# A hybrid decoder trunk: first projection tiles ahead of the norm, down transfers released by ring places, the value residual in layer 1 only

## The edit

Three things change together. First, x times the norm's gain, without the norm, is formed in a buffer of its own (`XG`, with the shift state of the samples beside it); the first three projection tiles take it, and the norm is multiplied in when VectorE copies their results (the 8 extra columns are copied as they are). The squares move to GpSimd, the sum of squares stands between the first tile and the second, and in layer 1 the scaling of x follows each block's last addition. The ring starts at place 2, so that three weight pairs are transferred ahead of the small tensors, in layer 1 already when the last down tile is done. Second, the value residual is computed in layer 1 alone, after tile 8; layer 0 copies its values on ScalarE. Third, the down transfers wait for the ring places 3 and 4 instead of for the scores, and the two first conversions stand among the score copies.

```diff
-        USES = [11, 11, 10, 9, 9]
+        USES = [10, 10, 11, 10, 9]
+        FIRST = 2
+        PLAIN = 3
...
             for l in range(DEPTH):
+                use = [0] * RINGP
+                if l:
+                    sp.wait_ge(S["dlo_done"], 4 + l * ND)
+                for n in range(3):
+                    pair((n + FIRST) % RINGP, d["wm"][l][2 * n:2 * n + 2].rearrange("s p m -> p s m"), l)
                 if l:
                     sp.wait_ge(S["arena_free"], l)
...
-                sp.wait_ge(S["sc_mm"], 12 * (l + 1))
+                for s in (3, 4):
+                    sp.wait_ge(ring_free[s], (l + 1) * USES[s] + 1)
...
-                need("mix_sq", 2 * l + 1)
-                for k in range(KD):
-                    ins = mm(bank[0][:, 0:T], ones, NSQ[:, k, :], k == 0, k == KD - 1)
-                ins.then_inc(S["mix_ss"], 1)
-                need("h_ready", l + 1)
-                need("smalls_in", 16 * NSMALL * (l + 1))
-
-                for k in range(KD):
-                    ins = mm(bank[2][0:32, 0:TS], VW1[:, k, :], hT[:, k, :], k == 0, k == KD - 1)
-                ins.then_inc(S["xv_mm"], 1)
...
-                z_tiles(0, 20)
+                need("xg_ready", l + 1)
+                need("extra_in", 32 * l + 16)
+                z_tiles(0, 1, src=XG)
+                need("mix_sq", 2 * l + 1)
+                for k in range(KD):
+                    ins = mm(bank[3][:, 0:T], ones, NSQ[:, k, :], k == 0, k == KD - 1)
+                ins.then_inc(S["mix_ss"], 1)
+                z_tiles(1, PLAIN, src=XG)
+                need("h_ready", l + 1)
+                need("smalls_in", 16 * NSMALL * (l + 1))
+                z_tiles(PLAIN, 8)
+                if l:
+                    for k in range(KD):
+                        ins = mm(bank[2][0:32, 0:TS], VW1[:, k, :], hT[:, k, :], k == 0, k == KD - 1)
+                    ins.then_inc(S["xv_mm"], 1)
+                z_tiles(8, 20)
...
-                for n in range(16):
+                for n in range(4 * len(lora)):
...
-                for n in range(2):
-                    down_hi(n, n, n, 0, n4)
+                for n in range(12):
+                    tc, m = n // 4, P if n < 8 else DEC
+                    need("sc_mm", l * 12 + n + 1)
+                    f(SC[tc][0:m, (n % 4) * 4:(n % 4) * 4 + 4].rearrange("p a b -> p (a b)"),
+                      bank[4 + n % 2][0:m, :], ACT.Copy).then_inc(S["sc_evac"], 1)
+                    if n in (3, 7):
+                        down_hi(n // 4, n // 4, n // 4, 0, n4)
...
+                need("mix_std", 2 * l + 1)
+                step(dve.reciprocal(NRM[:], NRM[:]))
+                plain_out(0)
+                done(tt(hT[:, :, 0:T], XG[:, :, 0:T], rows(NRM[:], KD), ALU.mult), "h_ready", l + 1)
+                for c in range(1, PLAIN):
+                    plain_out(c)
...
-                need("lora_evac", l * 16 + 12)
-                step(ts(VG, VG, par(l, "on"), ALU.mult))
-                step(ts(V1[:], V1[:], par(l, "on"), ALU.mult))
-                for j in range(NW):
-                    ins = stt(V1[:, j], V[:, j], par(l, "off"), V1[:, j], ALU.mult, ALU.add)
-                step(ins)
-                step(tt(KK, V1[:], V, ALU.subtract))
-                step(tt(KK, KK, VG, ALU.mult))
-                step(tt(V, V, KK, ALU.add))
+                if l:
+                    need("lora_evac", l * 12 + 12)
+                    step(tt(KK, V1[:], V, ALU.subtract))
+                    step(tt(KK, KK, VG, ALU.mult))
+                    step(tt(V, V, KK, ALU.add))
+                else:
+                    need("lora_evac", 8)
...
+                for k in range(KD + 1):
+                    if k < KD:
+                        gather(2 * NGRP - 1, (k,), 0)
+                    if k and l + 1 < DEPTH:
+                        need("out_evac", added + k)
+                        ins = scaled(l + 1, k - 1)
...
             for l in range(DEPTH):
+
+                for k in range(KD):
+                    if l:
+                        pool.wait_ge(S["out_evac"], 4 + (l * 2 * NGRP - 1) * KD + k + 1)
+                    ins = pool.tensor_tensor(NSQ[:, k, :], xT[:, k, :], xT[:, k, :], ALU.mult)
+                ins.then_inc(S["mix_sq"], 1)
```

More of the change, by code:

```diff
@@ L230, in build @@
         NSQ = at(WORK, KD, T)
+        XG = at(WORK + KD * T, KD, TS)
         mixer_memory.close()
@@ L295, in build @@
         RAWD, RAWU = 6, 0
-        names = """par_in smalls_in lb_in lb_exp mix_sq mix_ss mix_std h_ready z_mm z_evac xv_mm
+        names = """par_in smalls_in xg_ready lb_exp mix_sq mix_ss mix_std h_ready z_mm z_evac xv_mm
             xv_evac zs_ready lora_in lora_mm lora_evac decay_in decay_out kk_sq kk_ss kk_std prep_done bon_done
@@ L355, in _ @@
             sp.dma_start(xT[:], d["x"]).then_inc(S["par_in"], 16)
-            for dst, src in ((CP[:], d["cp"]), (PAR[:], d["par"]), (COM[:], d["com"])):
+            for dst, src in ((PAR[:], d["par"]), (CP[:], d["cp"]), (COM[:], d["com"])):
                 sp.dma_start(dst, src).then_inc(S["par_in"], 16)
             use = [0] * RINGP
+            def shift_state(l):
+                sp.dma_start(XG[:, :, T:TS], d["sh"][l]).then_inc(S["extra_in"], 16)
+            shift_state(0)
             def pair(slot, src, l, n=2, i=0):
@@ L373, in _ @@
                     sp.dma_start(dst, src).then_inc(S["smalls_in"], 16)
-                use = [0] * RINGP
                 wm = d["wm"][l]
@@ L381, in rtiles @@
                     return wm[bass.ds(i * step + (base + off), n)].rearrange("s p m -> p s m")
-                with sp.Fori(0, 3) as i:
-                    for s in range(RINGP):
-                        pair(s, rtiles(0, i, 10, 2 * s, 2), l, i=i)
-                use = [3] * RINGP
[L387 to L392, removed]
+                for n in range(3, RINGP):
+                    pair((n + FIRST) % RINGP, tiles(2 * n, 2), l)
+                use = [1] * RINGP
+                with sp.Fori(0, 2) as i:
+                    for n in range(RINGP):
+                        pair((n + FIRST) % RINGP, rtiles(2 * RINGP, i, 2 * RINGP, 2 * n, 2), l, i=i)
+                use = [3] * RINGP
+                for n in range(3 * RINGP, 37):
+                    s = (n + FIRST) % RINGP
+                    pair(s, tiles(2 * n, 2), l)
                     use[s] += 1
@@ L467, in _ @@
                 sp.dma_start(ACTS[:, HALF - EXTRA:HALF, :], XD).then_inc(S["extra_in"], 16)
+                if l + 1 < DEPTH:
+                    sp.wait_ge(S["extra_in"], 32 * (l + 1))
+                    sp.wait_ge(S["pre_mm"], 2 + (l + 1) * NK)
+                    shift_state(l + 1)
                 for g in range(NGRP + 2, NGRP + 14):
@@ L510, in _, with z_tiles @@
                 use = [0] * RINGP
-                need("mix_sq", 2 * l + 1)
-                for k in range(KD):
-                    ins = mm(bank[0][:, 0:T], ones, NSQ[:, k, :], k == 0, k == KD - 1)
-                ins.then_inc(S["mix_ss"], 1)
-                need("h_ready", l + 1)
-                need("smalls_in", 16 * NSMALL * (l + 1))
-                for k in range(KD):
-                    ins = mm(bank[2][0:32, 0:TS], VW1[:, k, :], hT[:, k, :], k == 0, k == KD - 1)
-                ins.then_inc(S["xv_mm"], 1)
-                def z_tiles(first, end, at=0):
+                def z_tiles(first, end, at=0, src=hT):
                     for c in range(first, end):
-                        slot = c // 2 % RINGP
+                        slot = (c // 2 + FIRST) % RINGP
                         if c % 2 == 0:
@@ L529, in z_tiles @@
                         need("z_evac", l * 38 + c + 1)
-                        proj(bank[at + c % 2][:, 0:TS], 2 * slot + c % 2, hT, TS).then_inc(S["z_mm"], 1)
+                        proj(bank[at + c % 2][:, 0:TS], 2 * slot + c % 2, src, TS).then_inc(S["z_mm"], 1)
                         if c % 2:
@@ L533, in z_tiles @@
                             use[slot] += 1
-                z_tiles(0, 20)
-                need("lora_in", 3 * (l + 1))
-                need("zs_ready", 2 * (l + 1))
-                lora = [(W2A2[0:64], LW[0:64]), (W2A2[64:128], LW[64:128]), (VW2[0:32], XVS[0:32]), (G2, SGX)]
-                for n in range(16):
+                need("xg_ready", l + 1)
[14 more added lines that the diff above has]
+                z_tiles(8, 20)
+                need("lora_in", 3 * (l + 1))
+                need("zs_ready", l + 1)
+                lora = [(W2A2[0:64], LW[0:64]), (W2A2[64:128], LW[64:128]), (G2, SGX)]
+                if l:
+                    lora.insert(2, (VW2[0:32], XVS[0:32]))
+                for n in range(4 * len(lora)):
                     if n >= 4:
-                        need("lora_evac", l * 16 + n - 3)
+                        need("lora_evac", l * 12 + n - 3)
                     w, x = lora[n // 4]
@@ L545, in _ @@
                 z_tiles(20, 22)
-                need("lora_evac", l * 16 + 16)
+                need("lora_evac", l * 12 + 4 * len(lora))
```

(97 more changed lines are left out.)

## What the kernel has to compute

```python
h = rmsnorm(x, p["norm_mix_g"])                    # x * rsqrt(mean(x*x) + eps) * g
z_r, z_h, z_s, z_g = jnp.split(h @ p["w_in"], IN_SPLITS, axis=-1)
z_r = token_shift(z_r, h_prev @ p["w_in"][:, :RWKV_COLS], p["shift_mu"])
r, k, v, xw, xa, xg = jnp.split(z_r, RWKV_SPLITS, axis=-1)
if vres is None:                                   # layer 0
    v_first = v
else:                                              # layer 1
    w1, mu, w2, v0 = vres
    xv = token_shift(h @ w1, h_prev @ w1, mu)
    v = v + (v_first - v) * jax.nn.sigmoid(v0 + xv @ w2)
...
x = x + y                                          # merged branches
x = x + peer_ffn(rmsnorm(x, p["norm_ffn_g"]), ...) # PEER: queries, scores, top-k, all experts' down and up
```

## Baseline

| | |
|---|---|
| median of 3 runs | 2914.13 us (2911.62 to 2917.84) |
| profiled execution, own time | 2910.13 us |
| its span | 2908.2 us |
| PE busy, share of the span | 2733.0 us, 94% |
| DVE / ACT / POOL busy | 1810.6 / 1124.2 / 1021.8 us |
| chain that ended last: PE, issue, DVE, POOL | 67%, 10%, 10%, 10% |
| mean granted TensorE clock | 0.976 |
| PE waiting for DVE arena L1391 | 64.6 us, 21 times |
| PE waiting for DVE hT L1399 | 12.7 us, 4 times |
| PE waiting for ACT DHL L1009 | 10.5 us, 2 times |

### Its profile

One profiled execution on the slowest core, in us unless ns is written; L12 is line 12 of the kernel. 1 busy time (PEld: TensorE's weight loads), 2 busy tenths in 40 slices (PEclk: granted clock), 3 DMA queues, 4 the chain that ended last, 5 costly groups with the idle time before them and its releaser, 6 DMA issues.

```text
span 2908.2 us, 55197 instructions
## 1 busy us (share of the span) xinstructions
PE 2733.0 (94%) x20638; PEld 2523.1 (87%) x20638; DVE 1810.6 (62%) x3331; ACT 1124.2 (39%) x1746; POOL 1021.8 (35%) x428
## 2 busy tenths in 40 slices
PE   7989999999998999999988999999999989999998
PEld 5777777889997999999966877778999979999997
DVE  1564463289688455688817636623995974556887
ACT  1312330344487444444303123203444864444443
POOL 0000010468822666444300001103888036654432
PEclk9999999999999999999999999999999999999999
DMA  5322223255545666455452223232555355664553
GB/s 182 115 76 88 91 90 131 86 175 169 172 148 201 200 197 202 167 210 195 153 176 78 91 73 105 91 130 102 171 172 174 141 213 199 202 202 158 221 181 116
DMA packets 145452, 439.48 MB, mean 151 GB/s; under 512 B 62066, under 2 KB 63602, under 8 KB 127028
## 3 DMA queue, kind: packets, MB, share of 16 engines
q1 hardware_dynamic: 132548, 400.84, 40.7%
q10 hardware_dynamic: 12784, 37.00, 3.3%
HBM read 407.10 MB, written 30.15 MB: 150 GB/s over the span
## 4 chain that ended last, share of the span: by engine, by line
PE 67%; issue 10%; DVE 10%; POOL 10%; ACT 2%; DMA 0%; POOLq 0%; DVEq 0%; ACTq 0%; SPq 0%
PE banks L482 67%; POOL DHL L1938 9%; DVE arena L1391 3%; ACT arena L1009 1%; DVE OHG L1391 1%; DVE ACTS L1391 1%; POOL arena L1926 1%; DVE OHE L1391 1%; DVE hT L1399 1%; DVE arena L1720 0%; DVE arena L1492 0%; DVE AHL L1391 0%; DVE UHL L1391 0%; DVE arena L1395 0%; ACT L1009 0%
## 5 line engine op out<-in xcount | busy, mean ns | idle before, releaser
L482 PE MATMUL banks<-HHL,DHL 128*128 128x264 f32 x6432 | 809.3, 287 | 22.6 <-POOL DHL L1938 11.5
L482 PEld LDWEIGHTS banks<-HHL,DHL 128*128 128x128 f32 x6432 | 797.1, 190 | 31.3 <-POOL DHL L1938 16.0
L482 PE MATMUL banks<-AHL,UHL 128*128 128x264 f32 x6144 | 763.4, 285 | 12.1 <-DVE AHL L1391 10.4
L482 PEld LDWEIGHTS banks<-AHL,UHL 128*128 128x128 f32 x6144 | 756.7, 189 | 14.3 <-issue 14.2
L1938 POOL TENSOR_TENSOR DHL<-ring,DHL 128x1024 fp32r<-128x1024 f32 x240 | 603.2, 2518 | 339.4 <-ACT DHL L1009 337.4
L1391 DVE TENSOR_TENSOR xT<-xT,banks 128x264 f32<-128x264 f32 x1040 | 403.2, 423 | 394.4 <-PE banks L482 393.0
L482 PE MATMUL banks<-hT,ring 128*128 128x272 f32 (+1 forms) x2304 | 558.0, 399 | 10.0 <-issue 7.8
L482 PEld LDWEIGHTS banks<-hT,ring 128*128 128x128 f32 x2304 | 439.7, 194 | 107.8 <-issue 23.1
L1944 POOL TENSOR_TENSOR UHL<-ring,UHL 128x1024 fp32r<-128x1024 f32 x128 | 308.7, 2412 | 475.6 <-ACT UHL L1009 475.6
L1009 ACT ACTIVATE UHL<-ring 128x1024 fp32r<-128x1024 f32 (+1 forms) x208 | 252.9, 1253 | 475.3 <-PE banks L482 459.7
L1009 ACT ACTIVATE arena<-banks 128x264 f32<-128x264 f32 (+6 forms) x226 | 98.4, 454 | 630.9 <-PE banks L482 583.3
(11 more groups left out here) (117 smaller groups left out, 1869.3 us busy)
## 6 DMA issues: line engine op xcount, KB each, us to landing
ring<-down SPq DMA_DIRECT2D x256, 512.0 KB, 3.5
ring<-up SPq DMA_DIRECT2D x128, 1024.0 KB, 4.9
ring<-wm SPq DMA_DIRECT2D x100, 1024.0 KB, 5.0
second_gates<-ring ACTq DMA_DIRECT2D x22, 768.0 KB, 4.4
hT<-second_gates SPq DMA_DIRECT2D x32, 528.0 KB, 5.0
ACTS<-extra_acts SPq DMA_DIRECT2D x2, 2112.0 KB, 9.6
arena<-hs ACTq DMA_DIRECT2D x2, 1280.0 KB, 6.3
o_hs<-arena ACTq DMA_DIRECT2D x2, 1280.0 KB, 4.9
```

The source lines that it names most:

```text
L482: return pe.matmul(out, lhsT, rhs, start=start, stop=stop)
```

## Expected

TensorE was taken to bound the kernel. Gains at the layer entries, the recurrence's preparation and the start of the down products summed to 43 us; less 2 for the start, 41: 2873 us, range 2863 to 2886 us.

## Measured

The kernel now needs 1.6% less time.

The changed kernel takes 2865.40 us, median of 4 runs (2861.55 to 2868.03), against 2912.88 us (2911.52 to 2917.84) for the kernel before, measured beside it: a ratio of 0.9835 with a 95% interval of 0.9823 to 0.9847, 47.5 us less.

A forecast was written before the change was run, and what follows sets the result against it.

The forecast's parts named there:

- Layer 0's entry: Start of layer 0: three projection tiles need only the scaled x, so the fourth comes earlier; 16 us gained.
- The fourth tile: Layer 0's entry: the fourth projection tile starts at about 27 us, where the old order would reach it at 43.
- The small tensors: Start of the kernel: three weight pairs go ahead of small tensors that the fourth tile needs; 2 us taken off.
- Layer 1's entry: Start of layer 1: the residual's product only moves, so idle times of 3.03 and 5.84 us go; about 8.5 us.
- The preparation: Before the recurrence: TensorE waits for VectorE, which loses value residual operations; 6.5 us in layer 0, about 3 in layer 1.
- The square-root step: Layer 0's preparation of the recurrence: this step, between the value residual operations, takes some of the gain back.
- The start of the downs: Start of the down products: earlier transfers and conversions cut the 5.17 us wait; 4.5 us a layer, 9 in all.

## Looking back

### Why the prediction had the direction and the places, and missed most of the sizes

The kernel became 47.5 us faster (2912.9 to 2865.4 us, ratio 0.9835 with an interval of 0.9823 to 0.9847), where 41 were forecast. The main cause is that TensorE no longer stands idle for the norm where a layer begins and for the first weights where the down products begin, and no longer works at a low clock behind these waits: with only the norm put ahead of all tiles again 14.7 us came back at the two entries, and with only the down transfers and conversions put behind the scores again 15.3 us at the two starts of the downs. By TensorE's start times in the two traces the entries of the two layers gave 25.3 us, the starts of the down products 16.2, the preparations of the recurrence 10.6, smaller differences 3.0, and one new wait took 6.4 back, 48.7 us in all. At layer 1's entry and at the downs the prediction counted the idle time, but nothing for the lower clock at which TensorE works behind it.

- **Layer 0's entry was to give 16 us and gave 13.** The fourth tile was put at 27 us and came at 30.8. The first tile started at 12.8 us and not at 11, since the scaling of x took VectorE 5.3 us. It took 6.2 us, where a tile takes 3.8 later; the sum of squares, which was TensorE's first work before, fell from 5.3 to 3.7. The first work is the longer one in both orders, though the granted clock reads 1.00 there; why was not tried. The third tile still waited 0.8 us. The small tensors, for which 2 us were taken off, made no wait.
- **Layer 1's entry was to give 8.5 us and gave 12.2.** The two idle times of 3.0 and 5.8 us were counted, and all but 1.4 and 0.3 us of them went. Not counted was the clock behind them: it was 0.70 in the sum of squares and 0.57 in the residual's input product, and is 1.00 now, and these two are 4.5 us shorter. With the norm put back ahead of all tiles, and nothing else of the change undone, the entries of both layers lost 14.7 of their 25.3 us again, 11.1 of them idle time for the norm and 3.2 slower tiles at a clock of 0.82 to 0.83, and the kernel took 2883.8 us. The other 10.6 us belong to what that run kept, the early weights and scaling and the residual's product, which took 6.6 us ahead of layer 0's tiles before; they were not undone one by one.
- **The preparation was to give 6.5 and 3 us and gave 7.3 and 3.4.** The step is right: VectorE sets the start of the matrices. The operations on the value residual, counted as seven, are nine instructions; in the kernel before they fill 7.2 us in layer 0, and the masking part that left layer 1 fills 3.35 (1554.80 to 1558.15 us). The square-root step, for which 0.7 us were taken off, took nothing back. Operations of the same sizes put back on a scratch buffer in layer 0 brought 7.2 us back, and 2872.9 us in all, with TensorE's work unchanged.
- **The start of the downs was to give 4.5 us a layer and gave 7.5 and 8.7.** The term itself was right: the first down matmul stands 12.0 us behind the start of the scores, 4.3 and 4.5 us earlier than before. Priced at nothing were the slow matmuls behind the wait, which the prediction quotes at 10.6 us: from the first down matmul to the 65th it is 8.5 us now, 2.4 and 2.3 less. In the kernel before, the first down product took 5.7 and 5.6 us at a granted clock of 0.52 and 0.54, now 3.3. With this part of the change alone undone the stage was 7.8 and 7.6 us longer, the kernel took 2882.6 us, and the first product took 5.4 and 4.6 us. With ten matmuls whose result nobody reads added in that wait the clock was full and the product took 3.8 us; the last 0.5 us is GpSimd's subtraction of 2.4 us, which the product needs and which now stands during the scores. The stage as a whole was only 0.6 and 0.2 us shorter with the ten, as the first transfer took 0.6 and 0.3 us longer in that execution and a little was lost later. So the split between clock and subtraction rests on the rows of the first product, not on a time.
- **What the prediction did not see** is the wait in SyncE's queue. Layer 1's shift state shares a semaphore with the stored activations, so SyncE waits for their landing before it issues the shift state, and the up transfers stand behind it: 6.4 us lost in layer 0. With the shift state issued twelve up transfers later, 5.7 us came back in that stage and the kernel took 2860.7 us.

That the total came within the range of 2863 to 2886 us is in part luck: terms that were too small, one that was too large and a loss not seen partly cancelled. What stays open is 0.8 to 1.8 us a layer at the downs, which the lead gained after the first 64 matmuls, and the 3.0 us of the smaller differences; neither was isolated.

### What to carry to other kernels

An idle time of the matrix engine costs more than its length where the matmuls behind it run at a lower clock on the critical path: 0.8 to 2.8 us behind waits of 3 to 6 us here. Price it beside the wait. To see whether a stage gained it, read the rows from one engine's step to the next: the first down transfer took 3.3 to 4.5 us to the conversion behind it from one execution to another, enough to hide such a gain in the stage's total. When a first tile is brought forward, follow its whole chain, transfer, conversion, correction, and not only the first wait that the profile names. A wait put into a queue that issues transfers delays every transfer behind it, even one that has nothing to do with it: place it where what it waits for has long happened.

### What the runs showed of the hardware that was not expected

The same work takes up to 4.3 us more or less from one execution to the next, and the granted clock goes with it. From the recurrence matrices to the scores the eight kernels profiled here do the same work; in their two layers it took 426.5 to 427.1 us where the granted clock from the end of the first matrices to the scores was 0.98, 429.3 to 430.8 at 0.97, and 430.3 to 430.8 at 0.96. Why the clock differs there was not tried. In layer 0 the changed kernel needed 427.0 us and the one with the shift state moved 430.3. The stretch from 301 to 381 us by halves (TensorE alone: length, busy, clock), changed kernel:

```profile
301.00:341.00 40.00, 35.00 (x206) 1.00 0.39 139
341.00:381.00 40.00, 37.42 (x246) 0.96 0.18 60
```

and with the shift state moved:

```profile
301.00:341.00 40.00, 36.05 (x188) 0.91 0.39 138
341.00:381.00 40.00, 37.42 (x239) 0.91 0.18 60
```

The granted clock is 0.91 where it was 1.00 and 0.96, and fewer matmuls fit into the same time. So differences of a few us were read from the stages of the traces here, not from the times.

VectorE's scaling of one block of x took 0.66 us in layer 0, while GpSimd squared beside it, and 0.35 us in layer 1, between additions and with GpSimd squaring too. The transfers differ as well: the DMA engines' busy share was 1.01 in the first stretch and 0.00 in the second. But the last two of layer 1, which stand directly behind one another, took 0.99 us together, so the order is the nearer reason; it was not tried by itself.
